# DeltaNet scan: gate sums spread by transfers into the decay buffer instead of by products with the identity

## What was changed

Ahead of the scan of each layer eight transfers write `g_row` (after ScalarE has made it) into a buffer in HBM. During the scan one transfer for each chunk and direction reads the four rows of that chunk and writes them to all 128 partitions of `ex` (2 KB in each), once the previous contents of `ex` have been used. "arg" then reads and writes `ex`, in place. That holds for 17 of the 20 chunks of a layer; for the first of both directions and the second of the forward one the product with the identity stays. "gram" no longer waits for "arg", only for the PSUM banks to be free. The transfers are issued by SyncE, before the loads of the output projection's weights, which follow in its order.

```diff
+        def gate_by_dma(s_, q):
+            return (s_, q) not in ((0, 0), (0, 1), (1, 0))
...
+                sp.wait_ge(sems["dn_gates2"], 3 * (L + 1))
+                for q in range(2):
+                    for h in range(H):
+                        at_row = 32 * h + 16 * q
+                        sp.dma_start(d["gates"][q, :, h, :], g_row[at_row:at_row + NT, q, :]).then_inc(sems["sel_in"], 16)
+                sp.wait_ge(sems["sel_in"], SEL_AND_GATES * (L + 1))
+                for s_ in range(1, NT):
+                    for q in range(2):
+                        if gate_by_dma(s_, q):
+                            sp.wait_ge(sems[f"u_kq{q}"], 2 * (NT * L + s_))
+                            row = d["gates"][q, scan_tiles[s_][q]].rearrange("h c -> (h c)").unsqueeze(0).broadcast_to([P, H * P])
+                            sp.dma_start(sc[q]["ex"].rearrange("p h c -> p (h c)"), row).then_inc(sems[f"u_g{q}"], 16)
                 for n_ in mine[PREP_HALVES:]:
                     load(n_)
...
-                    if what == "gsum":
+                    if what == "gsum" and not gate_by_dma(s_, q):
...
                     if what == "gram":
-                        pe.wait_ge(sems[f"u_decay{q}"], nth(f"u_decay{q}", 2 * s_ + 1))
+                        if gate_by_dma(s_, q):
+                            pe.wait_ge(sems[f"u_packed{1 - q}"], nth(f"u_packed{1 - q}", s_ + q))
+                        else:
+                            pe.wait_ge(sems[f"u_decay{q}"], nth(f"u_decay{q}", 2 * s_ + 1))
...
-                A(flat(g_row), ps[:, 5, 2 * P:4 * P], ACT.Copy)
+                A(flat(g_row), ps[:, 5, 2 * P:4 * P], ACT.Copy).then_inc(sems["dn_gates2"], tally("dn_gates2"))
...
                     if what == "arg":
-                        if lv == 0:
+                        if lv == 0 and gate_by_dma(s_, q):
+                            tally(f"u_g{q}", 16)
+                            act.wait_ge(sems[f"u_g{q}"], nth(f"u_g{q}", gates_here(q, s_)))
+                        if lv == 0 and not gate_by_dma(s_, q):
                             act.wait_ge(sems[f"u_g{q}"], nth(f"u_g{q}", s_ + 1))
...
-                        m = A(b["ex"][:, lv, :], ps[:, scan_banks(s_, q)[lv // 2], (lv % 2) * P:(lv % 2 + 1) * P], ACT.Relu,
+                        sums = b["ex"][:, lv, :] if gate_by_dma(s_, q) else ps[:, scan_banks(s_, q)[lv // 2], (lv % 2) * P:(lv % 2 + 1) * P]
+                        m = A(b["ex"][:, lv, :], sums, ACT.Relu,
                               bias=g_tok[:, lv, at_col:at_col + 1], scale=-1.0)
```

More of the change, by code:

```diff
@@ L42 @@
 SCAN_MASKS = LEVELS + 1
+SEL_AND_GATES = 16 * (1 + 2 * H)
 ADA_WITH = [[(0, 2), (0, 3), (0, 4), (0, 5), (1, 0), (1, 1)], [(1, 2), (1, 3), (1, 4), (1, 5)]]
@@ L592, in build, with gates_here @@
         scan_tiles = [(s_, CT - 1 - s_) for s_ in range(CT)] + [(CT + s_, NT - 1 - s_) for s_ in range(NT - CT)]
+        def gate_by_dma(s_, q):
+            return (s_, q) not in ((0, 0), (0, 1), (1, 0))
+        def gates_here(q, s_):
+            return sum(16 if gate_by_dma(n_, q) else 1 for n_ in range(s_ + 1))
         def scan_banks(s_, q):
@@ L1184, in dn_norm @@
                 turns(4, 4, range(4))
-                pe.wait_ge(sems["sel_in"], 16 * (state["norms"] + 1))
+                pe.wait_ge(sems["sel_in"], SEL_AND_GATES * state["norms"] + 16)
                 state["norms"] += 1
@@ L3077, in program @@
         d["kept"] = nc.dram_tensor("kept_x", (P, KT, NLAT), F32, kind="Internal").ap()
+        d["gates"] = nc.dram_tensor("gate_sums", (2, NT, H, P), F32, kind="Internal").ap()
         d["out"] = nc.dram_tensor("out_x", (P, KT, NLAT), F32, kind="ExternalOutput").ap()
```

## What the kernel has to compute

```python
g_cum = jnp.cumsum(log_g.reshape(b_, h_, n, c_), axis=-1)
decay = jnp.exp(jnp.where(incl, g_cum[..., :, None] - g_cum[..., None, :], -jnp.inf))
a_mat = jnp.where(strict, jnp.einsum('bhncd,bhnsd->bhncs', kb, k) * decay, 0.0)
...
qk = jnp.einsum('bhncd,bhnsd->bhncs', q, k) * decay
...
def step(s, inp):
    w_i, u_i, kt_i, gl_i, qd_i, qk_i = inp
    s_new, v_new = _delta_update(s, w_i, u_i, kt_i, gl_i)
```

## The kernel as it stood

| | |
|---|---|
| median of three runs | 3909.84 us (3905.84 to 3919.23) |
| span of the profiled execution, longer than the median by 0.1% | 3913.7 us |
| TensorE busy / VectorE / ScalarE / GpSimd | 94% / 49% / 28% / 25% |
| chain of work that ended last | TensorE 84%, VectorE 7%, ScalarE 4% |
| scan of layer 1, stretch 900 to 920 us | TensorE 19.36 us, weight loads 15.38, VectorE 11.32, ScalarE 9.41, GpSimd 10.35; granted clock 1.00; DMA share 0.02 |
| start of that scan, 766 to 780 and 780 to 800 us | granted clock 0.55 and 0.63; 1.00 from 800 us on |
| layer 2's scan, 2770 to 2790 and 2790 to 2880 us | granted clock 0.67 and 0.90 |
| buffer `ex` free (end of "qkd") until the next "arg" writes it, in the step from 848 us on | q = 0: 850.27 to 869.42 us |
| gaps of TensorE marked "issue" amid one "y" or "u", 846 to 872 us | 0.3 to 0.6 us, one every 4 us or so |

### One profiled run, no edit

How to read it: one execution, slowest core, us unless ns; L and a number is a source line. 1 busy time by engine, 2 the same in 40 slices (tenths; PEclk the granted TensorE clock), 3 DMA queues, 4 the chain that set the end, 5 groups by cost and what they waited for, 6 DMA issues and landing times.

```text
span 3913.7 us, 78656 instructions
## 1 busy us (share of the span) xinstructions
PE 3681.4 (94%) x33990; PEld 3034.6 (78%) x33990; DVE 1919.7 (49%) x3377; ACT 1100.0 (28%) x2490; POOL 991.9 (25%) x731
## 2 busy tenths in 40 slices
PE   6999999899899999999998999999899899999997
PEld 4667888677678888888886668888677678888885
DVE  3355556455565333333357454556354564444445
ACT  3454233344322111111114453252343231111111
POOL 1000100145114333333313000100254043434341
PEclk8999999899899999999998999999898899999999
DMA  4240000100100101010111120000100101111111
GB/s 185 87 173 33 23 23 14 68 4 4 45 22 33 44 32 43 32 43 32 43 41 76 65 108 23 23 12 22 51 4 4 54 33 54 43 54 43 49 48 54
DMA packets 30530, 180.54 MB, mean 46 GB/s; under 512 B 2592, under 2 KB 8224, under 8 KB 15136
## 3 DMA queue, kind: packets, MB, share of 16 engines
q1 hardware_dynamic: 28944, 173.66, 11.9%
q10 hardware_dynamic: 1296, 2.61, 0.2%
HBM read 167.87 MB, written 8.39 MB: 45 GB/s over the span
## 4 chain that ended last, share of the span: by engine, by line
PE 84%; DVE 7%; ACT 4%; issue 2%; DMA 1%; POOL 1%; ACTq 0%; DVEq 0%; POOLq 0%; SPq 0%
PE ps L1404 39%; PE ps L801 9%; PE ps L811 8%; PE ps L836 4%; PE ps L934 4%; PE ps L976 2%; PE ps L1267 2%; PE ps L1276 1%; PE ps L1241 1%; PE ps L1304 1%; PE ps L1331 1%; PE ps L1357 1%; PE ps L1019 1%; PE ps L845 1%; PE ps L1041 1%
## 5 line engine op out<-in xcount | busy, mean ns | idle before, releaser
L1404 PE MATMUL ps<-Yn_parts,ring_parts 128*128 128x512 f32 (+1 forms) x3888 | 798.7, 367 | 2.4 <-DVE Yn_parts L2673 2.1
L1404 PEld LDWEIGHTS ps<-Yn_parts,ring_parts 128*128 128x128 f32 x3888 | 671.0, 189 | 126.8 <-DVE Yn_parts L2673 5.4
L1404 PE MATMUL ps<-temp_parts,ring_parts 128*128 128x512 f32 (+1 forms) x2560 | 726.2, 369 | 5.0 <-DVE Hn_parts L2614 3.6
L2933 POOL TENSOR_TENSOR ring_parts<-ring,consts 128x2048 fp32r<-128x2048 f32 x62 | 286.6, 4623 | 1154.2 <-DMA ring<-in_ff 1154.2
L2561 DVE SCALAR_TENSOR_TENSOR Xn<-ps,mods,Xn 128x256 f32<-128x256 f32 (+1 forms) x364 | 251.7, 691 | 575.3 <-PE ps L1404 504.5
L1404 PEld LDWEIGHTS ps<-temp_parts,ring_parts 128*128 128x128 f32 x2560 | 464.8, 189 | 88.1 <-DVE Hn_parts L2614 4.1
L801 PE MATMUL ps<-ring_parts,Xn_parts 128*128 128x256 f32 x2560 | 506.8, 293 | 24.1 <-DVE Hn_parts L2172 16.2
L1404 PE MATMUL ps<-Hn_parts,ring_parts 128*128 128x512 f32 (+1 forms) x1280 | 471.6, 368 | 0.0
L801 PEld LDWEIGHTS ps<-ring_parts,Xn_parts 128*128 128x128 f32 x2560 | 419.1, 196 | 27.3 <-issue 22.6
L1976 ACT ACTIVATE Yn<-ps 128x256 f32<-128x256 f32 (+1 forms) x160 | 88.6, 554 | 1237.8 <-PE ps L1404 1237.8
L2672 DVE TENSOR_TENSOR Yn<-Yn 128x256 f32<-128x256 f32 (+1 forms) x160 | 180.5, 1128 | 400.9 <-ACT Yn_parts L1978 400.9
(11 more groups left out here) (333 smaller groups left out, 5146.2 us busy)
## 6 DMA issues: line engine op xcount, KB each, us to landing
ring<-in_ff SPq DMA_DIRECT2D x64, 1024.0 KB, 4.7
ring<-in_ada SPq DMA_DIRECT2D x22, 2048.0 KB, 9.1
ring<-in_halves SPq DMA_DIRECT2D x28, 1024.0 KB, 4.8
Xn<-in_x SPq DMA_DIRECT2D x1, 5120.0 KB, 14.8
Hn<-in_ada SPq DMA_DIRECT2D x2, 2048.0 KB, 20.8
Xn<-in_x SPq DMA_DIRECT2D x2, 2048.0 KB, 18.2
kept_x<-Xn SPq DMA_DIRECT2D x4, 1024.0 KB, 4.2
Xn<-kept_x SPq DMA_DIRECT2D x1, 4096.0 KB, 12.8
```

The costliest lines, as they stand in the source:

```text
L1404: m = pe.matmul(ps[:, bank, 0:hi - lo], w[a][:, k, j * P:(j + 1) * P], x[b][:, k, lo:hi], start=(k == 0 and part == 0), stop=(k == k_n - 1 ...
L2933: link(TT(by(half_hi[s]), by(half[s]), spread(ones, 1, HALF // P), ALU.mult))
```

## On the chip

The kernel needs nearly the same time, 0.33% more.

| | before | changed |
|---|---|---|
| median, 13 runs each | 3907.52 us (3900.44 to 3919.23) | 3921.28 us (3914.74 to 3930.34) |
| ratio | | 1.0033, 95% interval 1.0024 to 1.0041 |
| profiled execution, span | 3913.7 us | 3913.8 us (its own time 3915.55 us, among the fastest of its runs) |
| TensorE busy | 3681.4 us | 3668.0 us |
| mean granted clock of TensorE | 0.967 in the profile | 0.962 in the profile, 0.956 to 0.962 in the 13 runs |

The change costs 0.33%, about 13 us, where 0.4% less was forecast. Outside the two scans nothing moved: from 1060 to 2770 us TensorE is busy for 1654.4 us before and 1655.5 us after, both at a clock of 0.99.

What follows compares the result with a forecast made beforehand. TensorE was taken to set the scan's pace, busy 19.36 of 20 us. Gains of 11.5, 1.6 and 4.3 us sum to 17 us; less 2 us given back by ScalarE or VectorE, 3895 us, range 3880 to 3911.

Steps and rivals of the forecast that it cites:

- nothing around it waits for another engine: Between the two "x2" in the scan: removing the q = 1 group saves 0.64 us, 18 times, 11.5 us.
- the clock only at the scan's start: Low clock at the scan's start, 0.55 and 0.63, may end sooner or later, worth several us either way.
- should be hidden: Transfers into `ex` during the scan: 256 KB landed in 6.2 us, `ex` free 19 us ahead of the next "arg".
- The prediction's own way to the other side: 34 transfers crowd DMA engines, delaying TensorE's instructions 1 us each: near 3927 us; slower by over 0.3% had chance 0.08.
- 1.6 and 4.3 us: For q = 0, 16 times each: "b" starts some 0.1 us earlier (1.6); "gram" skips its 0.27 us wait for "arg" (4.3).

## Afterwards

### Why the prediction was wrong

The prediction was 3895 us, 0.4% faster. Measured was 3921.28 us against 3907.52 us, ratio 1.0033.

- **The main cause: the product of the backward direction (q = 1) did cost its time, but it also held TensorE's clock.** The prediction took 0.64 us for each of its 18 groups as pure gain, 11.5 us, because "nothing around it waits for another engine". At full clock that nearly came out: a step, one chunk of each direction, is 0.4 to 0.6 us shorter without this product, in three pairs of kernels. What the prediction put at nothing was the clock. Without the product the second "y", "x2" and "u" are one unbroken run of small products, TensorE stops in or near it to wait for instructions (up to 1.59 us; 18 gaps of 0.8 us or more in the two scans, 13 before), and the granted clock falls from 1.00 to 0.50: seven times in the two scans of the changed kernel against once before, 48 us at half clock against 4. With that product alone put back, its result unread, the ratio went from 1.0033 to 1.0006 and the mean clock from 0.959 to 0.965 (before: 0.966); without the transfers the same step went from 1.0007 to 0.9983 and from 0.960 to 0.966. Where the product of the forward direction was also done, and both kernels ran on one chip in the same rounds, it took 3935.62 us down to 3921.86 us and the clock up from 0.956 to 0.964. So its removal cost 0.24 to 0.34%, about 10 to 14 us, instead of gaining 11.5. One unread product of 128x256 in its place did the same (1.0006).
- **The clock as the currency.** The mean clock of all runs fell from 0.966 to 0.959. Within the runs of before, 0.001 of clock goes with 2.9 us, in those of the changed kernel with 1.6 us; 0.007 are 11 to 20 us, an estimate. Between the forecast gain of this product and its measured loss lie 21 to 25 us, so the clock accounts for half of it or more, and perhaps not for all. The prediction looked at the clock only at the scan's start and let it stand at full level elsewhere. The Trainium skill, "TensorE: Matmul & The Clock Gate", Part 1 ("What's actually happening"), says that the throttled state is the default and that activity releases it. The trace agrees: 1.00 up to the 1.59 us gap at 875 us, 0.50 from 878 us on.
- **A pause alone does not do it.** Without a product in the place of q = 1, 21 of the 43 gaps of 0.8 us or more were followed by a fall within 4 us (three kernels); with one, 14 of 60 (five kernels). What around a gap decides it was not isolated, and in the first scan the product held the clock only in part: 0.95 to 0.97 there in all seven changed kernels, 1.00 before.
- **The transfers are not free, though hidden.** The prediction said that they "should be hidden". They landed in 3.2 us into a buffer that is free some 19 us ahead, so that is right for the wait. Yet without them the ratio was lower by 0.26 points (1.0033 to 1.0007) and, with the product of q = 1 in place, by 0.23 (1.0006 to 0.9983), and before with the transfers added and the products kept took 0.22% more (0.08 to 0.36). That is 9 to 10 us for 34 transfers, some 0.3 us each. The prediction's own way to the other side, instructions delayed by the transfers, had 1 us each. Whether this is how they cost is not shown: in single profiles the gaps amid a group of TensorE add up to 30.1 us with transfers and 24.0 us without (798 to 1000 and 2820 to 3010 us), 25.6 and 20.5 us in the pair with the product of q = 1, which points that way. But the 16 KB packets that bring TensorE's instructions took about 1.0 us in the median with or without the transfers, so they were not slower under way; whether they started later no record tells, and no run moved the transfers.
- **What was right in sum, and wrong in its parts.** Without transfers and with the product of q = 1 there remain the missing product of q = 0 and the earlier start of the keys' and queries' product. Forecast were 1.6 and 4.3 us, 5.9 together; measured 0.17% (0.01 to 0.32%), 7 us. The parts can be read at full clock. "b" begins 0.20 us earlier after "a", not 0.1, which is 3.2 us for 16. The keys' and queries' product of q = 0 begins 0.35 us after the last product ahead of it started, against 0.42 us before, so only 0.07 us came of the 0.27 us that it waited for ScalarE: 1.1 us instead of 4.3. Most of that wait ran beside TensorE's product still in work. That the two terms meet the measured sum is partly luck. Putting the product of q = 0 back cost 0.23 points without and 0.16 points with that of q = 1 beside it.
- **The sum.** Minus 0.17%, plus 0.24% for the missing product of q = 1, plus 0.26% for the transfers is plus 0.33%; it must come out, since the terms are the steps from one measured kernel to the next. Each ratio has an interval of 0.08 to 0.18 points to either side, so a single difference is only just clear of zero; that of the product showed in three pairs of kernels, that of the transfers in three. Where the transfers are left out, the decays are other numbers; that these change the time is not ruled out for those runs.

### What to carry to other kernels

In this kernel TensorE's time in a run of very small products had two prices: the array time, some 0.5 us a step for the product taken out, and the clock, 3 to 14 us at half level after a pause. Before taking a longer product out of such a run, look at the gaps marked "issue" next to it and at the granted clock in stretches of a few us; a product that no one waits for may be what lets the instructions catch up and keeps the clock up. And judge by the mean clock of many runs: the profiled execution here had the span of before, while the median was 0.33% above.

### What was not expected of the hardware

- The gaps marked "issue" are waits for instructions: TensorE went on 1.36 to 1.43 us (medians of the eight kernels) after a 16 KB packet of the kind "instruction" had ended. At 65 instructions a us in the scan (6506 products and 6499 weight loads in 200 us) and a packet every 3.8 us, one packet brings some 250 of them, an estimate.
- In the changed kernel gaps of TensorE of 0.83 to 1.59 us were followed by 3 to 14 us at half clock. In the kernel before one of 1.43 us (at 2830 us) was, and those of 1.05, 1.18 and 1.40 us (at 886, 932 and 2880 us) were not. The length of the gap alone doesn't decide it.
- A step with such a fall took 27.3 us (2885.1 to 2912.3 us, half clock from 2897 to 2911), one at full clock 22.5 us.
- Equal work in two places had opposite effects: put back between the two "x2" it took 0.27 points off, put back between "a" and "b" it added 0.23 (each give or take some 0.2, an estimate from the intervals). The kernel with the one and the kernel with the other, timed beside each other, lay 18.8 us apart (3916.84 and 3935.62 us).
- Four activations of 128x128 took 1.28 us from SBUF and 1.14 us from PSUM.
